# Hybrid decoder step on eight cores: output products of a row side by side, residual rows in a ring of seven halves, first norm's root on GpSimd

**Profile.** The page is one execution under the profiler, slowest core; times in us unless marked ns, Lnnn a source line. Parts: engine busy times, 40 slices in busy tenths (PEclk is TensorE's granted clock), DMA queues, the critical chain, the costliest instruction groups (busy, mean ns, idle before and its releaser), DMA issues.

```text
span 1469.6 us, 26888 instructions; the slowest of 8 cores (1453.1 to 1469.6 us)
## 1 busy us (share of the span) xinstructions
PE 1250.5 (85%) x8285; PEld 627.5 (43%) x8436; DVE 974.2 (66%) x1954; ACT 761.1 (52%) x1346; POOL 187.0 (13%) x236
## 2 busy tenths in 40 slices
PE   1888679997899888868887998988999989877996
PEld 0554334443444344434443444443555444433442
DVE  0655745676566677766797677677687676886745
ACT  1565546744754347637554457637665436634430
POOL 1230211100000220020432220000000220000001
PEclk9899799999999999999999999999999999998998
DMA  9999799694588994454786563333333439233342
GB/s 150 215 199 217 140 184 240 152 262 144 136 234 187 221 233 151 140 192 151 246 248 196 178 168 114 135 130 118 142 118 125 144 109 257 95 129 122 144 156 104
DMA packets 60093, 247.01 MB, mean 168 GB/s; under 512 B 6050, under 2 KB 22562, under 8 KB 36978
## 3 DMA queue, kind: packets, MB, share of 16 engines
q1 hardware_dynamic: 52338, 200.87, 41.0%
q0 software_dynamic: 7616, 44.40, 19.9%
HBM read 237.86 MB, written 60.97 MB: 203 GB/s over the span
## 4 chain that ended last, share of the span: by engine, by line
PE 56%; DVE 14%; DMA 11%; issue 9%; ACT 8%; POOL 1%; DVEq 1%; SPq 0%; ACTq 0%; POOLq 0%
PE pb L657 28%; PE pb L664 15%; PE pb L983 6%; DMA sb_wbuf<-Wb 3%; DMA sb_wbuf<-W 2%; DMA sb_rowmask<-rowmask 2%; DVE sb_stat L1255 2%; DVE sb_S L1403 2%; DMA Wb<-sb_wbuf 2%; DMA ss_wbuf<-W 1%; PE pb L674 1%; DVE sp_x L1450 1%; ACT sb_tg L1094 1%; ACT L1184 1%; PE pb L701 1%
## 5 line engine op out<-in xcount | busy, mean ns | idle before, releaser
L657 PE MATMUL pb<-sp_ke,sb_wbuf 128*128 128x512 bf16 x1366 | 315.0, 380 | 7.3 <-ACT sp_ke L1197 1.8
L657 PEld LDWEIGHTS pb<-sp_ke,sb_wbuf 128*128 128x128 bf16 x1408 | 133.7, 98 | 154.7 <-issue 8.3
L664 PE MATMUL pb<-sb_wbuf,sp_xTb 128*128 128x512 bf16 (+1 forms) x550 | 130.0, 381 | 11.9 <-DVE sp_bufA L1460 7.8
L664 PE MATMUL pb<-sb_wbuf,sb_xTb 128*128 128x512 bf16 (+1 forms) x554 | 127.9, 377 | 13.5 <-DMA sb_wbuf<-Wb 7.9
L1217 ACT ACTIVATE sp_rg<-pb 128x512 f32<-128x512 f32 x88 | 52.6, 597 | 134.7 <-PE pb L657 125.3
L1094 ACT ACTIVATE sb_tg<-pb 128x512 f32<-128x512 f32 x108 | 64.2, 594 | 93.3 <-PE pb L664 89.6
L983 PE MATMUL pb<-sb_wbuf,sb_xe 128*128 128x512 bf16 x438 | 101.3, 386 | 10.2 <-DMA sb_wbuf<-W 7.5
L664 PE MATMUL pb<-sb_wbuf,sp_kb 128*128 128x512 bf16 x336 | 85.7, 398 | 15.1 <-ACT sp_kb L1178 11.7
L1365 DVE TENSOR_TENSOR sb_xe<-sb_xe,sb_masks 128x512 bf16<-128x512 bf16 x136 | 55.2, 422 | 64.0 <-ACT sb_xe L1125 61.4
L657 PE MATMUL pb<-sb_xTb,sb_wbuf 128*128 128x512 bf16 x371 | 89.1, 390 | 8.6 <-ACT sp_bufA L1137 2.6
L1499 DVE SCALAR_TENSOR_TENSOR sp_rg<-sp_rg,sb_cw 128x512 f32<-128x512 f32 (+1 forms) x110 | 74.6, 678 | 16.2 <-ACT sp_rg L1220 13.0
(11 more groups left out here) (281 smaller groups left out, 2222.0 us busy)
## 6 DMA issues: line engine op xcount, KB each, us to landing
sb_wbuf<-Wb SPq DMA_DIRECT2D x113, 1024.0 KB, 5.7
sb_wbuf<-W POOLq DMA_DIRECT2D x27, 1024.0 KB, 12.4
Wb<-sb_wbuf SPq DMA_DIRECT2D x27, 1024.0 KB, 11.2
sb_xe<-xtok SPq DMA_DIRECT2D x34, 256.0 KB, 5.0
y<-sp_x SPq DMA_DIRECT2D x16, 512.0 KB, 3.2
Wb<-W POOLq DMA_DIRECT2D x10, 512.0 KB, 15.6
sp_bufA<-s SPq DMA_DIRECT2D x10, 512.0 KB, 5.0
hs<-sp_bufA SPq DMA_DIRECT2D x10, 512.0 KB, 4.3
```

The lines of the kernel that those rows point to most:

```text
L657: ins = pe.matmul(pb[b][:, 0:n], lhsT=w[:, k, c4 * 128:(c4 + 1) * 128], rhs=rhs(k), start=(k == 0), stop=(k == 7))
L664: ins = pe.matmul(pb[b][0:m, a:512], lhsT=lhs(k), rhs=w[:, k, a:512], start=(k == 0), stop=(k == 7))
```

**Starting point.**

| | before |
|---|---|
| time, median of 3 | 1474.94 us (1473.62 to 1475.76) |
| profiled execution, slowest core, span | 1469.6 us |
| cores, spans | 1453.1 to 1469.6 us |
| TensorE busy | 1250.5 us, 85% |
| VectorE busy | 974.2 us, 66% |
| ScalarE busy | 761.1 us, 52% |
| GpSimd busy | 187.0 us, 13% |
| chain that ended last | PE 56%, DVE 14%, DMA 11%, issue 9%, ACT 8% |

**Reference program.**

```python
def trunk_layer(x, attn_fn, hgrn_fn, conv_buf, lb, w_in_l, norm_g_l, w_out_l, ln1_g_l, ln1_b_l,
                w_up_l, conv_w_l, conv_b_l, w_down_l, ln2_g_l, ln2_b_l):
    B, T = x.shape[:2]
    qa, ka, va, hq, hf, hi, hg, ga, gb = split_columns(x @ w_in_l)
    o_attn, attn_state = attn_fn(qa.reshape(B, T, N_HEADS, HEAD_DIM),
                                 ka.reshape(B, T, N_KV_HEADS, HEAD_DIM),
                                 va.reshape(B, T, N_KV_HEADS, HEAD_DIM))
    q, k, v, log_f = hgrn_gates(hq, hf, hi, lb)
    o_hg, hg_state = hgrn_fn(q, k, v, log_f)
    o_hg = rms_norm(o_hg.reshape(B, T, HG_VWIDTH), norm_g_l).astype(x.dtype) * jax.nn.silu(hg)
    merged = jax.nn.sigmoid(ga) * o_attn + jax.nn.sigmoid(gb) * o_hg
    x = layer_norm(DEEPNORM_ALPHA * x + merged @ w_out_l, ln1_g_l, ln1_b_l)
    ffn_out, conv_state = conv_ffn(x, conv_buf, w_up_l, conv_w_l, conv_b_l, w_down_l)
    x = layer_norm(DEEPNORM_ALPHA * x + ffn_out, ln2_g_l, ln2_b_l)
    return x, attn_state, hg_state, conv_state
```

**Patch.** In the merges of stages 1 to 3 a row's two products stand one piece of other work apart, with the keys' unit first, then both output units early. Pieces of next-stage work come from one list, one after each product. The place of the loads in SyncE's walk moves with the units. `xtok` becomes a ring of seven halves, of which seven are loaded ahead and the rest as places come free. The root of the first norm's variance moves from two ScalarE activations to two GpSimd operations.

```diff
--- before.py
+++ after.py
@@ -223,50 +223,48 @@
         rows = ([(0, ex)] if ex else []) + [(st, j) for j in range(4)]
         ku, kd, _, kv = keys(nxt)
         (u0, q0), (u1, q1) = queries(0), queries(1)
+        fill = [[kd[1]], [kv[0], kv[1]], [kv[2], kv[3]]]
+        fill = [[(nxt, k) for k in piece] for piece in fill] + f_unit(nxt, 0)
+        for u, q in ((u0, q0), (u1, q1)):
+            fill += [[(nxt, k) for k in (*u, q[0])]] + [[(nxt, k)] for k in q[1:]]
 
         def at(n, *kinds):
             for kind in kinds:
                 if 0 <= n < len(rows):
                     put(rows[n][0], (kind, rows[n][1]))
 
+        def work():
+            puts(fill.pop(0))
+
+        last = len(rows) - 1
+        put(nxt, *ku, kd[0])
         put(st, ("unit", U_O))
-        put(nxt, *ku, kd[0])
         at(0, "mtr")
+        work()
         for n, (s, j) in enumerate(rows):
-            if n < 3:
-                put(nxt, (kd[1], kv[0], kv[1])[n])
+            put(s, ("wo", j, 0))
+            at(n + 1, "mtr")
+            work()
+            if n == 0:
+                put(st, ("unit", U_O + 1))
+            put(s, ("wo", j, 1))
             if n < 2:
                 put(st, ("mrg", n + 2))
-            put(s, ("wo", j, 0))
-            at(n + 1, "mtr")
+            at(n, "ln1")
+            at(n - 1, "xb")
+            work()
+            if n == 2 and not ex:
+                work()
+            at(n - 1, "xtr")
             state_slot(st)
-        put(st, ("unit", U_O + 1))
-        fill = [[kv[2]], [kv[3]], [*u0, q0[0]], [q0[1]], [q0[2]]]
-        ahead = f_unit(nxt, 0)
-        for n, (s, j) in enumerate(rows):
-            put(s, ("wo", j, 1))
-            if n:
-                puts(ahead.pop(0))
-            if n == 2:
-                put(nxt, *fill[n])
-            at(n - 2, "xtr")
-            at(n - 1, "xb")
-            at(n, "ln1")
-            if n != 2:
-                put(nxt, *fill[n])
-        for p in ahead:
-            puts(p)
-        last = len(rows) - 1
-        tail = [*q0[2:]] if not ex else [q0[3]]
-        at(last - 1, "xtr")
-        put(nxt, *tail)
-        at(last, "xb")
-        put(nxt, *u1)
-        for n, q in enumerate(q1):
-            if n == 3:
-                at(last, "xtr")
-            put(nxt, q)
-            state_slot(st)
+        tail = len(fill)
+        for n in range(tail):
+            if n == tail - 2:
+                at(last, "xb")
+            work()
+            if n >= tail - 4:
+                state_slot(st)
+        at(last, "xtr")
 
     def up(st):
         other = {1: "halo", HOST[4]: "sample"}.get(st)
@@ -356,6 +354,15 @@
 CAST = {(0, u) for u in range(U_HG)} | {(1, u) for u in range(U_HG, NU_W) if u not in CONVERTED}
 XT = [(st, s[1]) for st, s in ORDER if s[0] == "mrg"]
 XTN = {sj: n for n, sj in enumerate(XT)}
+NTB = 7
+
+
+def host(st, j):
+    return st if st else HOST[j]
+
+
+WO = {st: [(s0,) + s[1:] for s0, s in ORDER if s[0] == "wo" and host(s0, s[1]) == st] for st in range(1, NST)}
+WON = {it: n for its in WO.values() for n, it in enumerate(its)}
 
 
 class Sig:
@@ -479,7 +486,6 @@
         cb = sb("cb", [128, NFF], F32)
         nhalf = sb("nhalf", [128, 1], F32)
         one = sb("one", [128, 1], F32)
-        epsln = sb("epsln", [128, 1], F32)
         wbuf = [sb(f"wbuf{i}", [128, 8, 512], BF16) for i in range(NWB)]
         stat6 = [sb(f"stat6{i}", [128, 2, 6], F32) for i in range(2)]
         mv = [sb(f"mv{i}", [128, 2], F32) for i in range(2)]
@@ -500,7 +506,7 @@
         Sbf = sb("Sbf", [128, 8, 128], BF16)
         xTb = {1: sb("xTb1", [128, 8, 512], BF16)}
         xe = sb("xe", [128, 7168], BF16)
-        xtok = [xe[:, 1024 * i:1024 * i + 1024].bitcast(F32) for i in range(5)]
+        xtok = [xe[:, 1024 * i:1024 * i + 1024].bitcast(F32) for i in range(NTB)]
         eTa = xe[:, 4096:7168]
         eT = [eTa[:, 1024 * i:1024 * i + 1024].rearrange("p (a q) -> p a q", a=2) for i in range(3)]
         eM = [sb(f"eM{i}", [128, 2, 256], BF16) for i in range(2)]
@@ -1177,13 +1183,6 @@
                     act.wait_ge(*G["tr_m"].at(st, j))
                     act.activation(out=late_T("mT", st, j), in_=ptv[bank("mtr", st, j)][:, :].rearrange("p (k t) -> p k t", t=128), func=AF.Copy
                                    ).then_inc(*G["mT"].up(st, j))
-                elif kind == "ln1":
-                    j = s[1]
-                    n = XTN[st, j] % 2
-                    act.wait_ge(*G["ln_mv"].at("ln1", st, j))
-                    act.activation(out=rs[n][:], in_=mv[n][:, 1:2], func=AF.Ln, bias=epsln[:], scale=1.0).then_inc(*G["ln_lv"].up(st, j))
-                    act.wait_ge(*G["ln_lv"].at(st, j))
-                    act.activation(out=rs[n][:], in_=rs[n][:], func=AF.Exp, scale=-0.5).then_inc(*G["ln_rs1"].up(st, j))
                 elif kind == "xb":
                     j = s[1]
                     n = XTN[st, j]
@@ -1232,7 +1231,7 @@
             act.wait_ge(*G["c_sp"].at("rowmask"))
             act.wait_ge(*G["c_sp"].at("rowmask"))
             act.wait_ge(*G["c_sp"].at("rowmask"))
-            act.wait_ge(*G["init"].at("epsln"))
+            act.wait_ge(*G["init"].at("one"))
             for st, s in ORDER:
                 if s[0] in ("hf", "hq", "lna", "lnb", "ket", "kd", "kvm", "kv", "q", "hi", "hg", "gb", "ga"):
                     if st and s == ("kd", 0):
@@ -1242,7 +1241,7 @@
                     project(st, s)
                 elif s[0] in ("meta", "sc", "hgo", "hgu", "sats", "str", "sbp", "sbu"):
                     mix(st, s)
-                elif s[0] in ("mtr", "ln1", "xb", "xtr", "uh", "u", "gelu"):
+                elif s[0] in ("mtr", "xb", "xtr", "uh", "u", "gelu"):
                     output(st, s)
 
 
@@ -1264,10 +1263,7 @@
             def ln_scale(which, st, j, src, gi, out=None):
                 n = XTN[st, j] % 2
                 dve.wait_ge(*G["ln_xg"].at(which, st, j))
-                if which == "ln1":
-                    dve.wait_ge(*G["ln_rs1"].at(st, j))
-                else:
-                    dve.wait_ge(*G["ln_rs"].at(which, st, j))
+                dve.wait_ge(*G["ln_rs"].at(which, st, j))
                 dve.scalar_tensor_tensor(out=src if out is None else out, in0=src, scalar=rs[n][:], in1=lnp[:, gi + 1, :], op0=ALU.mult, op1=ALU.add).then_inc(*G[which].up(st, j))
 
             def project(st, s):
@@ -1454,7 +1450,7 @@
                     dve.tensor_tensor(out=mb[XTN[st, j] % 2][:], in0=x1, in1=o1, op=ALU.add).then_inc(*G["mrg"].up(st, j))
                 elif kind == "wo":
                     j, half = s[1:]
-                    n = j if st else 4
+                    n = WON[st, j, half] % NTB
                     dve.wait_ge(*G[f"xtok{n}"].at(st, j, half))
                     dve.wait_ge(*G["mm_wo"].at(st, j, half))
                     dve.scalar_tensor_tensor(out=late("x1", st, j)[:, half * 512:(half + 1) * 512], in0=xtok[n], scalar=2.0 * ALPHA,
@@ -1516,7 +1512,6 @@
 
             dve.memset(ones_bf[:], 1.0).then_inc(*G["init"].up("ones"))
             dve.memset(one[:], 1.0).then_inc(*G["init"].up("one"))
-            dve.memset(epsln[:], 4.0 * LN_EPS).then_inc(*G["init"].up("epsln"))
             dve.memset(nhalf[:], -0.5).then_inc(*G["init"].up("nhalf"))
             dve.wait_ge(*G["c_sp"].at("rowmask"))
             dve.tensor_tensor(out=flb[:], in0=lbraw[:, 0, :], in1=lbraw[:, 1, :], op=ALU.subtract).then_inc(*G["init"].up("lb0"))
@@ -1581,7 +1576,7 @@
                 q0, q1 = qcols(st)
                 if kind == "unit":
                     i = INDEX[st, s[1]]
-                    if i in NEXT and UNITS[NEXT[i]] in CAST:
+                    if i in NEXT and UNITS[NEXT[i]] in CAST and UNITS[NEXT[i]] != (1, U_UP):
                         load(NEXT[i])
                     if st == 0 and s[1] == U_KV:
                         pool.dma_start(out=masks[:], in_=masks_d[:, :, :]).then_inc(*G["c_masks"].dma())
@@ -1631,11 +1626,13 @@
                     else:
                         pool.wait_ge(*G["mm_sU"].at(q - 1, 1))
                     pool.tensor_scalar(out=kem, in0=ke4, scalar1=rowmask[:, q:q + 1], scalar2=None, op0=ALU.mult).then_inc(*G["kem"].up(q))
-                elif kind == "ln2":
+                elif kind in ("ln1", "ln2"):
                     j = s[1]
                     n = XTN[st, j] % 2
                     pool.wait_ge(*G["ln_mv"].at(kind, st, j))
-                    rsqrt(rs[n][:], mv[n][:, 1:2], LN_EPS, "ln_rs", kind, st, j)
+                    rsqrt(rs[n][:], mv[n][:, 1:2], 4.0 * LN_EPS if kind == "ln1" else LN_EPS, "ln_rs", kind, st, j)
+                    if (kind, st, j) == ("ln1", 1, 3) and (1, U_UP) in CAST:
+                        load(INDEX[1, U_UP])
 
             pool.dma_start(out=xTw, in_=xw_d[:, :, :]).then_inc(*G["xTw"].dma())
             load(0)
@@ -1679,15 +1676,16 @@
                 sp.dma_start(out=wbuf[n].rearrange("p k c -> p (k c)"), in_=Wb_d[U_F]).then_inc(*G[f"wb{n}"].dma(st, U_F))
 
```

(49 more changed lines are left out.)

**Forecast.** TensorE was taken to set the pace in the merges of stages 1 to 3. The terms -17, +17.5, +4.5 and +1 summed to +6 us, 1481 us, range 1466 to 1491.

**Outcome.** The kernel now needs 2.1% more time.

| | before | after |
|---|---|---|
| median time | 1473.62 us | 1503.27 us |
| ratio of after to before, 95% interval | | 1.0207 [1.0187, 1.0228] |
| profiled execution, spans of the cores | 1453.1 to 1469.6 us | 1480.2 to 1498.2 us |
| ScalarE busy | 761.1 us | 721.1 us |

The change makes the kernel 2.1% slower, about 30 us.

A forecast was written before the change was run, and what follows sets the result against it.

The forecast's parts named there:

- The direction: Whole kernel: slower by 6 us, 1481 us; chances faster 0.27, same 0.16, slower 0.57.
- Step 1: Merges of stages 1 to 3: TensorE stalls 6.5, 4.5 and 6.5 us for the late second query unit, 17.5 together.
- Step 2: Merges of stages 1 to 3: waits for residual halves, transposed rows and cast row shrink, some 17 of 23 us back.
- Step 3: Stage 1's merge: the second output unit, by the casting load of 12.4 us, comes late, 4.5 us more.
- Step 4: Last merge, order unchanged: VectorE waits for GpSimd's root instead of ScalarE's, 1 us lost over four rows.

**Why the prediction was wrong.**

The kernel got 30 us slower (ratio 1.0207 [1.0187, 1.0228]), where +6 us had been forecast and +16 was the end of the range. The direction was right, the size was not.

**The main cause of the slowdown is the order of two weight loads in SyncE.** The load of the second query unit stands behind a step at which SyncE waits for the last output product, so it goes out only then, and behind another 1 MB unit. TensorE waited for it 7.3, 5.8 and 5.5 us in merges 1, 2 and 3 (means of the cores). With only the up unit's load moved behind the query unit's, all 18.6 us but 0.7 vanished and the ratio fell from 1.0207 to 1.0030, so this order costs 26 us.

**The term that failed most is the gain.** The prediction set 17 us of gain by the new order against its costs, and no run shows such a gain. Its price for the late weights was also too small, 17.5 us for 26, and the root, put at +1, gave 9 us back.

**Step 1, the stalls: right in kind and in waiting time, too small as a price.** The prediction counted 17.5 us of waits; 18.6 were there. It left out what follows each stop: the granted clock falls to 0.50, 1.2 GHz, while TensorE stands, and the next pieces run at that. On the slowest core, behind the stops 32 matmuls took 8.96 us in the first merge and 9.47 in the third instead of 7.07, and eight took 3.57 instead of 1.89 in the second. That is 1.9 + 2.4 + 1.7 = 6.0 us, which with the waits makes 24.6 of the 26. There was a row that could have warned: the last merge of the kernel before, with its stops of 4 us (length, TensorE's busy time and count, granted clock, DMA share, GB/s; slowest core):

```profile
1298.00:1338.80 40.80, 21.88 (x126) 0.83 0.28 100
```

The granted clock is 0.83 there, where the stretches on both sides have 0.97 and more. The Trainium skill, "TensorE: Matmul & The Clock Gate", section "HAM oscillation — how this bites in real kernels", describes this pattern, a wait for DMA that ends in matmuls at the low clock. This case's traces agree, with a granted clock of 0.50 behind the wait for a weight unit.

**Step 2, the gain in the merges: not there.** It was put at 17 of 23 us, by shorter waits for transposed rows, residual sums and cast rows. TensorE's waits in merges 1 to 3 other than for weights did fall from 35.3 to 26.4 us, by 9. But in the old order, with nothing changed except the root on GpSimd, they were 28.4 us: 7 of the 9 are the root's, among them the waits for values. The new order took away the 8.5 us for transposed rows and put others in their place. VectorE, which takes its work in order, now does a row's first norm ahead of its gate on a query of the next stage, and that gate frees a PSUM bank for TensorE: 3.1, 3.8 and 4.1 us of waits where there had been 0, 0.8 and 0. With the norm one piece later these 11.0 us went to zero, 8.4 came back at the residual sums, and the kernel was some 7 us faster (1.0158). Here too the pace behind a stop counts: after gate waits of 2.3 and 3.4 us eight matmuls took 3.5 and 3.4 us instead of 1.9.

**Step 3, the casting load in stage 1: nearly right in size, wrong unit.** It was to cost 4.5 us at the second output unit. The traces show 5.5 us, at the first, whose load had also moved back by one unit. With the first taken out of the casting loads, 4.0 us stood at the second instead: the two waits hide each other. With both taken out, and the query unit's load in time, the kernel took 1.0124 of the time before where it had taken 1.0030, because a late row's load then landed late (13.6 us of waiting), so the price in time stays open.

**Step 4, the root on GpSimd: wrong in sign.** The prediction saw the last merge (+1 us; it grew by 1.1) and nothing in the others. In the kernel before, with the root alone moved, merges 1 to 3 shortened by 2.8, 2.1 and 3.3 us and the kernel took 0.9939 of its time, 9 us less. What it frees is ScalarE's walk, which stood 28.9 us for variances and had 15 table loads for the root; without it the table loads of a core fell from 54 to 28.

```profile
L1184 ACT ACT_TABLE_LOAD x15 | 19.2, 1283 | 28.9 <-DVE sb_mv L1257 28.9
```

The Trainium skill, "ScalarE: Activation LUTs", section "What ACT_TABLE_LOAD costs", gives 1283 ns for such a load; the trace has the same. Put back on ScalarE in the changed order, the root costs 50 us (1.0551).

**The account.** Root alone, -9 us (0.9939). From there to the changed order with the query unit's load ahead of the up unit's, 0.9939 to 1.0030, +13 us: 7.5 of them stand ahead of the first merge (it begins at 330.9 us instead of 323.4), where the casting wait of 5.6 us is, and 2.6 in merges 1 to 3 (182.7 us instead of 180.1 together); the rest is not traced to a place. The order of the two loads, +26 us. Together +30. These are differences between runs, and what a part costs may depend on the others, as the root's does. What the ring of seven halves does by itself was not run; it lies in the 13.

**What to carry to other kernels.**

When weights are loaded by an engine that walks a list in order, look at what every wait in that walk holds back, not only at its own load: a unit whose slot is free can be late because an earlier step waits for another slot. Price a TensorE stop like those here, of 5 to 9 us, by the wait and by the matmuls at half clock behind it, 1.7 to 2.4 us more each. When an order is tightened, ask for each in-order engine which bank release now stands behind a long dependent chain; a tiny operation (a root of 128 values) in the wrong engine's walk cost 50 us here. And when several changes go in together, run each alone: the root's move by itself made the old kernel 9 us faster, and was hidden in a result of +30.

**What was not expected of the hardware.**

TensorE's half clock also followed stops shorter than those for weights, and not each of them. In the changed kernel's first merge (TensorE's timeline) eight matmuls took nearly twice their 1.89 us after stops of 3.00 and even 2.32 us, at granted clocks of 0.54 and 0.52, and in the second a stop of 2.94 us was followed by a transpose at full pace, at 1.00:

```profile
351.48 3.46 PE L663 MATMUL pb<-sp_xTb,sp_hv 128*128 128x512 bf16 x8 [3.00 <-DVE sp_x L1456]
361.61 3.51 PE L670 MATMUL pb<-sb_wbuf,sp_kb 128*128 128x512 bf16 x8 [2.32 <-DVE sp_gt L1279]
```

```profile
663.54 0.61 PE L949 MATMUL pb<-sb_ident,sb_mb 128*128 128x128 bf16 x8 [2.94 <-DVE sb_mb L1450]
```

GpSimd's two operations for a root, on 128 values each, mostly take 0.22 and 0.56 us, but in the changed kernel 184 of the 560 on the eight cores took about 1.3 us. Every one of these ran while VectorE was in its 1.28 us operation on 128x1024 f32 values of the norm, and none that ran clear of it was slow. But 138 short ones met the same operation, so meeting it is not enough; what decides was not tested.
